# Input in four quarters between the first weight chunks, constants behind it, and three products of a cleared tile ahead

## The chip, the core and the metric

One core of a Trainium2 chip runs the kernel. The time is device time in microseconds (us). TensorE (PE) multiplies and transposes, VectorE (DVE) and ScalarE (ACT) work elementwise and move results out of PSUM, GpSimd (POOL) does elementwise work and issues some transfers, SyncE (SP) issues most of them. PEld in a row is PE's load of stationary operands.

## What is computed

256 tokens of 1024 features pass two layers of a first block and one layer of a second. The opening, on which the change works, is the first feed-forward half of the first layer:

```python
def _swiglu(x, w_in, w_out):
    gate, up = jnp.split(x @ w_in, 2, axis=-1)
    return (jax.nn.silu(gate) * up) @ w_out

x = _layernorm(DEEPNORM_ALPHA * x + FFN_RES * _swiglu(x, ffn1_w_in[l], ffn1_w_out[l]), ln1_g[l], ln1_b[l])
```

Behind it follow a mixer with three branches (differential attention, a state-space scan with a convolution, stick-breaking attention), a second feed-forward half, and then, after both layers, a block with a delta rule, windowed attention and a routed mixture of 32 experts. All is float32.

## The kernel before, in words

**Numbers in two parts.** A float32 product is made of three products: every operand is split in a rounded high part and a low part (the rest), and `three` (L279 to L283) adds high by high, low by high and high by low. Weights come from memory in chunks of 128 x 1024 (512 KB), each in two transfers of 256 KB, through a ring of 12 raw slots. ACT rounds a chunk to its high part (`round_chunk`, L250 to L252), DVE takes the low part in place (`split_chunk`, L254 to L256). High parts have a ring of 6. PE counts chunks it is done with in `used`; SP's `load` (L245 to L248) and ACT's `tick_act` wait for that count.

**The opening.** SP asks for the identity, for all of x (1 MB, L3847), and then for the chunks in the order in which the layers use them. ACT's queue issues four small loads of parameter rows (`load_columns`, L868). POOL's queue issues the other constants (982 KB, L3906) at once, and POOL then waits for them. PE waits for identity and x, and turns x in four groups of four 128 x 128 transposes (`ToFeatures.pe`, L331), each group into one PSUM bank from 0 to 3. ACT rounds each group (L336), DVE takes its low part (L341): xT. Then PE transposes the parameter rows into bank 7 (`turn_pe`, L873); ACT makes SiLU and a copy of them (`turn_act`, L877 and L878). PE waits for both (`pieces.turned`, 2) before it enters the first layer. ACT rounds the first six chunks only behind `turn_act`, in its program order, and DVE splits them behind its four xT operations:

```python
        for kp in range(4):
            turn_x.act(act, kp, kp)
        pieces.turn_act(act)
        for n in range(NH):
            round_chunk(act, stream[n])
```

**The feed-forward half** is `Gated`, with 11 units of 256 hidden columns. A unit has four gate-and-up chunks (`G[u]`; 12 products of 512 columns each, `chunk_products`, banks 6 and 7 for unit 0, 4 and 5 for the others) and two down chunks (`Dn[u]`, L644, banks 0 to 3). PE's order: unit 0, then the first two chunks of unit 1, transposes of unit 0's hidden tile (L630), the other two chunks, the down products of unit 0, and so on. The stream's order is G[0] (chunks 0 to 3), G[1] (4 to 7), Dn[0] (8 and 9), G[2], Dn[1] and so on. ACT's order in unit 0: round chunks 6, 7 and 8 as PE gives back 0, 1 and 2, then both SiLUs (L711), then chunks 9 to 11. DVE splits the same chunks, and makes the gate products (L770) behind chunk 8. From the third unit on SP also issues one load of modulation weights per unit (L900), which POOL multiplies (L908 to L912). The norm behind the half reads rows that POOL loads (L948 and L949) as soon as PE has turned x; it and POOL's power need the constants first.

**Elsewhere** the change touches only semaphores: those of the scan (`Scan`) and of the delta rule, where a number of single counters each stand for one step of PE, of DVE or of POOL.

Of the kernel before, what the change touches and what calls it, by code (L numbers as in the profile page):

```python
# [34 lines left out]
P = 128  # L35
TT = 2
# [99 lines left out]
def build(nc, A, out, stop=99):  # L136
# [393 lines left out]

    class Gated:
# [64 lines left out]
        def sp(self, sp):  # L596
            for u in range(2):
                for c in self.G[u]:
                    load(sp, c)
            for c in self.Dn[0]:  # L600
                load(sp, c)

            def unit(u, i):
                for c in self.G[u] + self.Dn[u - 1]:
                    load(sp, c, i)
                if self.gap is not None and u < KT + 2:
                    self.gap.sp(sp, u - 2)
            self.all_units(sp, unit)
            for c in self.Dn[-1]:
                load(sp, c)  # L610
# [243 lines left out]
    class ModulationPieces:  # L854
# [16 lines left out]
        def turn_pe(self, pe):  # L871
            pe.wait_ge(self.rows_par, 64)
            pe.transpose(ps[:, 7, 0:72], self.rows, ident[0:72, 0:72]).then_inc(self.turned, 1)  # L873

        def turn_act(self, act):
            act.wait_ge(self.turned, 1)
            nc.scalar.activation(cols2[:, 0:KT], ps[:, 7, 0:KT], ACT.Silu)  # L877
            nc.scalar.copy(cols2[:, KT:72], ps[:, 7, KT:72]).then_inc(self.turned, 1)  # L878
# [506 lines left out]
    class Scan:  # L1385


        par, norm_par, pad, cw_turned, cw_done = sem("b_par"), sem("b_norm_par"), sem("b_pad"), sem("b_cw_turned"), sem("b_cw")
        dt_abs, dt_log, decay_done = sem("b_dt_abs"), sem("b_dt_log"), sem("b_decay")
        cum, cum_done, turned, xs_done, cb, cb_done = sem("b_cum"), sem("b_cum_done"), sem("b_turned"), sem("b_xs"), sem("b_cb"), sem("b_cb_done")  # L1390
        spread, seg = sem("b_spread"), sem("b_seg")
        exped, weighed, out_done, finished = sem("b_exped"), sem("b_weighed"), sem("b_out"), sem("b_finished")
        xdt_done, ready, dt_turned = sem("b_xdt"), sem("b_ready"), sem("b_dt_turned")
# [27 lines left out]

        def load(self, pool):
# [17 lines left out]
        def turn_steps(self, pe, b):  # L1440
            pe.wait_ge(evac_act, b.evac_act)
            for t in range(TT):
                ins = pe.transpose(ps[:, b.banks[1], t * HB:(t + 1) * HB], self.dtT[:, t * P:(t + 1) * P], ident[0:HB, 0:HB])
            ins.then_inc(self.dt_turned, 1)
# [5 lines left out]
        def dve_steps(self, dve, b):  # L1450
            dve.wait_ge(self.dt_turned, self.l + 1)
            nc.vector.tensor_copy(dt_raw, ps[:, b.banks[1], 0:TT * HB].rearrange("p (t h) -> p t h", t=TT)).then_inc(evac_dve, 1)

        def turn_taps(self, pe, bank):
            pe.wait_ge(self.par, (self.l + 1) * 80)
            pe.transpose(ps[:, bank, 0:self.N_PAR], self.raw, ident[0:self.N_PAR, 0:self.N_PAR]).then_inc(self.cw_turned, 1)

        def decays(self, pe, bank):
            pe.wait_ge(self.decay_done, self.l + 1)
            d = self.tab[:, 0:2, :].rearrange("p t h -> p (t h)")  # L1460
            pe.matmul(ps[:, bank, 0:2 * HB], const("upto"), d, start=True, stop=True)
            for t in range(TT):
                pe.matmul(ps[64 * t:64 * t + HB, bank, P:2 * P], self.tab[:, t, :], const("upto"), start=True, stop=True)
            pe.matmul(ps[:, bank, 2 * HB:3 * HB], const("ones"), self.tab[:, 0, :], start=True, stop=True).then_inc(self.cum, 1)

        def turn_x(self, pe, t):
# [4 lines left out]
            ins.then_inc(self.turned, 1)  # L1471

        def overlaps(self, pe):
# [6 lines left out]
            ins.then_inc(self.cb, 1)  # L1480
# [4 lines left out]
        def spread_table(self, pe, q):  # L1485
            if q == 0:
                pe.wait_ge(self.xs_done, (self.l + 1) * TT)
                pe.wait_ge(self.cum_done, self.l + 1)
# [24 lines left out]
        def act_taps(self, act, bank):  # L1513
            act.wait_ge(self.cw_turned, self.l + 1)
# [3 lines left out]
        def act_decay(self, act):  # L1518
            act.wait_ge(self.dt_abs, self.l + 1)
# [8 lines left out]
        def act_xs(self, act, t):  # L1528
            act.wait_ge(self.turned, self.l * TT + t + 1)
# [6 lines left out]
        def dve_decay(self, dve):  # L1536
# [4 lines left out]
            V.scalar_tensor_tensor(out=view(self.st, 0, TT, HB), in0=self.dtv, scalar=-1.0, in1=self.dtv, op0=ALU.mult, op1=ALU.max).then_inc(self.dt_abs, 1)  # L1541

        def dve_table(self, dve):
# [5 lines left out]
                                   op0=ALU.mult, op1=ALU.mult).then_inc(self.decay_done, 1)  # L1549

        def dve_cum(self, dve, bank):
            V = nc.vector
            dve.wait_ge(self.cum, self.l + 1)
# [4 lines left out]
            V.tensor_tensor(self.tab[:, 4, :], self.tab[:, 2, :], view_bank(bank, 3, HB)[:, 2, :], ALU.subtract).then_inc(self.cum_done, 1)  # L1558
# [13 lines left out]
        def dve_overlaps(self, dve):  # L1572
            V = nc.vector
            dve.wait_ge(self.cb, self.l + 1)
# [96 lines left out]
    class Mixer:  # L1671
# [47 lines left out]
        def pe(self, pe, before, norm):  # L1719
# [34 lines left out]
            for h in range(2 * len(third)):  # L1754
# [32 lines left out]
                elif h == 54:  # L1787
                    pe.wait_ge(scan.cum_done, self.l + 1)
# [349 lines left out]
    def ffn(l, w_in, w_out, gate, before, gap):  # L2138
# [9 lines left out]
        return Gated(UNITS, gate_up, down_rows, gate=gate, free=(pieces.copied, before.number) if before else None, gap=gap)  # L2148
# [276 lines left out]
    class DeltaRule:  # L2425
# [4 lines left out]
        par, pad, turned = sem("g_par"), sem("g_pad"), sem("g_turned")  # L2430
        pe_step, act_step, dve_step = sem("g_pe_step"), sem("g_act_step"), sem("g_dve_step")
# [5 lines left out]
        scaled2, split, splitT = (sem(f"g_{n}") for n in ("scaled2", "split", "splitT"))  # L2437
# [5 lines left out]
        mats, lt, masked, cleared, inverse = sem("g_mats"), sem("g_lt"), sem("g_masked"), sem("g_cleared"), sem("g_inverse")  # L2443
# [48 lines left out]
        def pool(self, pool):  # L2492
            nc.gpsimd.memset(xbc[:, :, 0:CONV - 1], 0.0).then_inc(self.pad, 1)
# [7 lines left out]
            self.multiply(nc.gpsimd, self.kd, self.k_, self.tab[:, 5, 0, :], 0).then_inc(self.scaled2, 1)  # L2501
# [3 lines left out]
            ins.then_inc(self.cleared, 1)  # L2505
# [188 lines left out]
        def act(self, act):  # L2694
# [18 lines left out]
            act.wait_ge(self.cleared, 1)  # L2713
# [79 lines left out]
        def dve(self, dve):  # L2793
# [6 lines left out]
            dve.wait_ge(self.scaled2, 1)  # L2800
# [90 lines left out]
    class Project:  # L2891
# [52 lines left out]
        def act(self, act):  # L2944
# [4 lines left out]
            act.wait_ge(delta.pad, 1)  # L2949
# [890 lines left out]
    in_par = sem("in_par")  # L3840
# [51 lines left out]
    def _(dve):  # L3892
        for kp in range(4):
            turn_x.dve(dve, kp, kp)
        for n in range(NH):
# [9 lines left out]
    def _(pool):  # L3905
        pool.dma_start(consts[:, P:N_CONSTS], A["shape_constants"][:, P:N_CONSTS]).then_inc(consts_par, 16)  # L3906
# [34 lines left out]
```

## Time and profile before

| | us |
|---|---|
| median of 3 runs | 2263.89 |
| lowest and highest | 2263.28, 2265.24 |
| span of the profiled execution | 2268.0 |
| its own time | not listed apart from the span |
| PE busy in it | 2207.9 |

The span goes from the first to the last instruction of one profiled execution; the runs were timed apart from it. In a timeline a row is: start, length, engine, line, operation, out<-in, count, and in brackets how long the engine stood idle before it and what ended that. Rows of PE overlap by the time a product takes to run out, so the distance of starts is what one costs.

### The profile page before, as it was taken

The page shows a single profiled execution, that of the slowest core. Times are in us where ns is not written, and L with a number is a line of the kernel's source. Part 1 is how long each engine was busy: PE and PEld are TensorE (multiplying, and loading weights), DVE is VectorE, ACT ScalarE, POOL GpSimd, SP SyncE. Part 2 cuts the span into 40 slices and gives each one's busy share as a digit, 9 for nine tenths or more (in the row PEclk, how much of TensorE's full clock was granted, in tenths as well). Part 3 has the DMA queues.
Part 4 walks back from the last instruction along what each step waited for, and adds up shares of the span by engine and source line. Part 5 has one row for each costly group of instructions (what it writes and reads, how often), then busy time and mean ns, then how long its engine had stood idle before and what let it go on. Part 6 is the DMA issues. An engine that isn't in the chain of part 4 may idle for free.

```text
span 2268.0 us, 33371 instructions
## 1 busy us (share of the span) xinstructions
PE 2207.9 (97%) x12388; PEld 1862.2 (82%) x12388; DVE 1621.7 (72%) x2101; ACT 1161.0 (51%) x1720; POOL 364.9 (16%) x177
## 2 busy tenths in 40 slices
PE   7999999999999999999999999999988998999999
PEld 6888898878888888888988788788887987887777
DVE  5776676688767767766766798677687635658997
ACT  4445465575454444445555654444455515447875
POOL 1541000000025513511000000144202300000000
PEclk9999999999999999999999999999989877999999
DMA  9765644344667658756543345587542005559996
GB/s 307 232 229 165 206 146 135 118 149 140 203 213 238 227 170 262 231 185 204 158 141 122 120 158 186 169 262 237 185 145 76 3 6 164 188 189 320 360 360 220
DMA packets 320169, 426.92 MB, mean 188 GB/s; under 512 B 28192, under 2 KB 220080, under 8 KB 320032
## 3 DMA queue, kind: packets, MB, share of 16 engines
q1 hardware_dynamic: 315904, 412.45, 56.0%
q0 software_dynamic: 4016, 12.63, 2.1%
q8 instruction: 84, 1.38, 0.2%
q14 instruction: 53, 0.43, 0.1%
q10 hardware_dynamic: 112, 0.04, 0.0%
HBM read 423.97 MB, written 1.05 MB: 187 GB/s over the span
## 4 chain that ended last, share of the span: by engine, by line
PE 89%; DVE 6%; issue 1%; ACT 1%; DMA 1%; DVEq 1%; POOL 1%; SPq 0%; POOLq 0%; ACTq 0%
PE ps L281 20%; PE ps L283 20%; PE ps L282 20%; PE ps L644 10%; PE ps L3670 4%; DVE lo L256 1%; DVE room L1369 1%; PE ps L1284 1%; PE ps L630 1%; PE ps L331 1%; POOL lo L270 1%; PE ps L1126 1%; PE ps L2597 1%; PE ps L2581 1%; PE ps L2591 0%
## 5 line engine op out<-in xcount | busy, mean ns | idle before, releaser
L256 DVE TENSOR_TENSOR lo<-raw,hi 128x1024 fp32r<-128x1024 f32 (+1 forms) x727 | 1003.2, 1399 | 361.9 <-ACT hi L252 353.8
L252 ACT CAST hi<-raw 128x1024 fp32r<-128x1024 f32 (+1 forms) x737 | 766.2, 1048 | 581.2 <-PE ps L283 437.8
L281 PE MATMUL ps<-hi,xT_hi 128*128 128x512 f32 x1392 | 555.0, 399 | 5.9 <-issue 4.4
L283 PE MATMUL ps<-hi,xT_lo 128*128 128x512 f32 x1392 | 543.3, 390 | 0.0
L282 PE MATMUL ps<-lo,xT_hi 128*128 128x512 f32 x1392 | 542.5, 390 | 0.0
L281 PEld LDWEIGHTS ps<-hi,xT_hi 128*128 128x128 f32 x1392 | 262.8, 189 | 58.1 <-issue 6.0
L283 PEld LDWEIGHTS ps<-hi,xT_lo 128*128 128x128 f32 x1392 | 262.5, 189 | 56.0
L282 PEld LDWEIGHTS ps<-lo,xT_hi 128*128 128x128 f32 x1392 | 263.0, 189 | 50.4
L910 POOL TENSOR_SCALAR room<-room,vecs 128x1536 f32<-128x1536 f32 x28 | 133.3, 4762 | 233.7 <-DMA room<-in_w_ada 233.7
L281 PE MATMUL ps<-xT_hi,hi 128*128 128x256 f32 (+1 forms) x560 | 164.7, 294 | 0.9 <-DVE xT_lo L2350 0.9
L283 PE MATMUL ps<-xT_hi,lo 128*128 128x256 f32 (+1 forms) x560 | 159.4, 285 | 0.0
L282 PE MATMUL ps<-xT_lo,hi 128*128 128x256 f32 (+1 forms) x560 | 159.4, 285 | 0.0
L644 PE MATMUL ps<-hi,hidT_hi 128*128 128x512 f32 x352 | 137.6, 391 | 0.0
L644 PE MATMUL ps<-hi,hidT_lo 128*128 128x512 f32 x352 | 137.3, 390 | 0.0
L644 PE MATMUL ps<-lo,hidT_hi 128*128 128x512 f32 x352 | 137.0, 389 | 0.0
L281 PEld LDWEIGHTS ps<-xT_hi,hi 128*128 128x128 f32 (+1 forms) x560 | 106.9, 191 | 5.7 <-issue 5.0
L282 PEld LDWEIGHTS ps<-xT_lo,hi 128*128 128x128 f32 (+1 forms) x560 | 106.9, 191 | 0.4
L283 PEld LDWEIGHTS ps<-xT_hi,lo 128*128 128x128 f32 (+1 forms) x560 | 106.7, 190 | 0.3
L912 POOL TENSOR_TENSOR room<-room 128x1536 f32<-128x1536 f32 x28 | 103.0, 3679 | 8.1 <-issue 4.7
L281 PE MATMUL ps<-hi,brT_hi 128*128 128x512 f32 x224 | 90.5, 404 | 1.7 <-DVE brT_lo L341 1.7
L283 PE MATMUL ps<-hi,brT_lo 128*128 128x512 f32 x224 | 89.1, 398 | 0.0
L282 PE MATMUL ps<-lo,brT_hi 128*128 128x512 f32 x224 | 89.0, 397 | 0.0
(546 smaller groups left out, 3156.6 us busy)
## 6 DMA issues: line engine op xcount, KB each, us to landing
raw<-in_w_mix_in SPq DMA_DIRECT2D x368, 256.0 KB, 2.9
raw<-in_ffn_w_in SPq DMA_DIRECT2D x352, 256.0 KB, 3.3
raw<-in_ffn_w_out SPq DMA_DIRECT2D x176, 256.0 KB, 2.9
raw<-in_w_gate SPq DMA_DIRECT2D x128, 256.0 KB, 4.9
raw<-in_w_up SPq DMA_DIRECT2D x128, 256.0 KB, 6.6
raw<-in_w_down SPq DMA_DIRECT2D x128, 256.0 KB, 5.5
room<-in_w_ada SPq DMA_DIRECT2D x32, 768.0 KB, 6.4
raw<-in_w_branch SPq DMA_DIRECT2D x96, 256.0 KB, 2.9
```

What stands on the lines that cost most here:

```text
L252: nc.scalar.copy(hi[c.hi_slot][:, 0:c.cols], raw[c.slot][:, 0:c.cols]).then_inc(rounded, 1)
L256: nc.vector.tensor_tensor(lo[c.slot][:, 0:c.cols], raw[c.slot][:, 0:c.cols], hi[c.hi_slot][:, 0:c.cols], ALU.subtract).then_inc(split, 1)
L270: nc.gpsimd.tensor_tensor(lo[c.slot][:, 0:c.cols], raw[c.slot][:, 0:c.cols], hi[c.hi_slot][:, 0:c.cols], ALU.subtract).then_inc(split, 1)
L281: pe.matmul(out, a[0], b[0], start=start, stop=False)
L282: pe.matmul(out, a[0], b[1], start=False, stop=False)
L283: return pe.matmul(out, a[1], b[0], start=False, stop=stop)
L331: ins = pe.transpose(ps[:, bank, at:at + P], self.src[:, t, k * P:(k + 1) * P], ident)
L630: ins = pe.transpose(ps[:, 6 + t, k * P:(k + 1) * P], hid[:, t, k * P:(k + 1) * P], ident)
L644: ins = pe.matmul(ps[:, 2 * t + half, :], a[p], w[q][:, cols], start=first and n == 0, stop=False, skip_group_check=True)
L910: nc.gpsimd.tensor_scalar(self.rows(k), self.rows(k), cols2[:, k:k + 1], None, ALU.mult)
L912: nc.gpsimd.tensor_tensor(pieces.acc, pieces.acc, self.rows(k), ALU.add).then_inc(pieces.multiplied, 1)
L3670: ins = pe.matmul(ps[:, self.sums(tile) + half, :], a[p], w[q][:, cols], start=first and n == 0, stop=False, skip_group_check=True)
```

## The change

x comes in four quarters of 256 columns (256 KB each), with a semaphore for each, and the SP queue carries one whole weight chunk behind each quarter. PE starts each group of transposes when its quarter is there. ACT and DVE round and split the chunk behind each group. The transposed parameter rows go to bank 5 instead of 7, and PE's wait for ACT's reading of them stands before unit 1 (`free`) instead of before the first layer. POOL issues the constants when the last quarter has landed. At the very start DVE clears 512 columns of `hidden`, and PE multiplies them three times into bank 7 (plain float32, results not used). Eleven single semaphores are merged into three counters of steps of one engine; five semaphores are new.

```diff
     class Gated:
...
         def sp(self, sp):
-            for u in range(2):
-                for c in self.G[u]:
+            for c in self.G[0]:
+                if c.n >= WITH_X:
                     load(sp, c)
+            for c in self.G[1]:
+                load(sp, c)
...
         def turn_pe(self, pe):
             pe.wait_ge(self.rows_par, 64)
-            pe.transpose(ps[:, 7, 0:72], self.rows, ident[0:72, 0:72]).then_inc(self.turned, 1)
+            pe.transpose(ps[:, 5, 0:72], self.rows, ident[0:72, 0:72]).then_inc(self.turned, 1)
...
-        return Gated(UNITS, gate_up, down_rows, gate=gate, free=(pieces.copied, before.number) if before else None, gap=gap)
+        return Gated(UNITS, gate_up, down_rows, gate=gate, free=(pieces.copied, before.number) if before else (pieces.turned, 2) if l == 0 and gap is not None and gap.first == 0 else None, gap=gap)
...
     def _(sp):
         sp.dma_start(ident, A["shape_constants"][:, 0:P]).then_inc(in_par, 16)
-        sp.dma_start(x[:], A["x"].rearrange("b (t p) d -> p (b t) d", p=P)).then_inc(in_par, 16)
+        for kp in range(4):
+            cols = slice(kp * 2 * P, (kp + 1) * 2 * P)
+            sp.dma_start(x[:, :, cols], A["x"].rearrange("b (t p) d -> p (b t) d", p=P)[:, :, cols]).then_inc(x_par[kp], 16)
+            load(sp, stream[kp])
...
     def _(pe):
         pe.sem_inc(used, NS)
-        pe.wait_ge(in_par, 32)
+        pe.wait_ge(warm_set, 1)
+        for n in range(WARM):
+            pe.matmul(ps[:, 7, :], warm[:, 0:P], warm, start=True, stop=True)
+        pe.wait_ge(in_par, 16)
         for kp in range(4):
+            pe.wait_ge(x_par[kp], 16)
             turn_x.pe(pe, kp, kp)
         pieces.turn_pe(pe)
-        pe.wait_ge(pieces.turned, 2)
...
         for kp in range(4):
             turn_x.act(act, kp, kp)
+            round_chunk(act, stream[kp])
         pieces.turn_act(act)
-        for n in range(NH):
+        for n in range(4, NH):
             round_chunk(act, stream[n])
...
     def _(dve):
+        nc.vector.memset(warm, 0.0).then_inc(warm_set, 1)
         for kp in range(4):
             turn_x.dve(dve, kp, kp)
-        for n in range(NH):
+            split_chunk(dve, stream[kp])
+        for n in range(4, NH):
             split_chunk(dve, stream[n])
...
     def _(pool):
+        pool.wait_ge(x_par[3], 16)
         pool.dma_start(consts[:, P:N_CONSTS], A["shape_constants"][:, P:N_CONSTS]).then_inc(consts_par, 16)
```

One of the merged waits stands for the others, which have the same form:

```diff
         def decays(self, pe, bank):
-            pe.wait_ge(self.decay_done, self.l + 1)
+            pe.wait_ge(self.dve_step, self.after_dve(self.DECAY))
```

## Rows read from the trace of the kernel before

**Rows 1.** The page: span, busy time, the chain by engine.

```profile
span 2268.0 us, 33371 instructions
...
PE 2207.9 (97%) x12388; PEld 1862.2 (82%) x12388; DVE 1621.7 (72%) x2101; ACT 1161.0 (51%) x1720; POOL 364.9 (16%) x177
...
PE 89%; DVE 6%; issue 1%; ACT 1%; DMA 1%; DVEq 1%; POOL 1%; SPq 0%; POOLq 0%; ACTq 0%
```

**Rows 2.** Timeline of all engines, 0 to 17 us.

```profile
0.74 0.39 SPq L3846 DMA_DIRECT2D consts<-in_shape_constants  x1
1.18 0.43 SPq L3847 DMA_DIRECT2D x<-in_x  x1
...
1.66 13.38 SPq L248 DMA_DIRECT2D raw<-in_ffn_w_in  x16
...
8.33 3.68 PE L331 MATMUL ps<-consts,x 128*128 128x128 f32 x16 [8.33 <-DMA x<-in_x]
...
11.80 0.33 PE L873 MATMUL ps<-consts,room 72*128 72x72 f32 x1
...
12.65 1.28 ACT L877 ACT_TABLE_LOAD   x1
12.66 0.69 DVE L341 TENSOR_TENSOR xT_lo<-ps,xT_hi 128x512 fp32r<-128x512 f32 x1 [0.16 <-ACT xT_hi L336]
...
14.11 4.84 ACT L252 CAST hi<-raw 128x1024 fp32r<-128x1024 f32 x5
...
15.20 5.76 DVE L256 TENSOR_TENSOR lo<-raw,hi 128x1024 fp32r<-128x1024 f32 x5 [1.84 <-ACT hi L252]
...
16.53 0.77 PE L281 MATMUL ps<-hi,xT_hi 128*128 128x512 f32 x1 [4.40 <-issue]
```

**Rows 3.** Same timeline: products of unit 0 and the first SiLU.

```profile
21.33 0.40 PE L283 MATMUL ps<-hi,xT_lo 128*128 128x512 f32 x1
...
29.51 0.39 PE L283 MATMUL ps<-hi,xT_lo 128*128 128x512 f32 x1
...
29.94 0.66 ACT L711 ACTIVATE hidden<-ps 128x256 f32<-128x256 f32 x2 [1.67 <-PE ps L283]
```

**Rows 4.** Chain of waits in order of time: start, us, what.

```profile
41.25 5.45 PE ps L644 x24
...
175.66 5.44 PE ps L644 x24
```

**Rows 5.** DMA issues, whole span: count, KB, median us to landing.

```profile
raw<-in_ffn_w_out SPq DMA_DIRECT2D x176, 256.0 KB, 2.9
```

**Rows 6.** DMA issues of the stretch 0 to 40 us.

```profile
x<-in_x SPq DMA_DIRECT2D x1, 1024.0 KB, 7.1
consts<-in_shape_constants POOLq DMA_DIRECT2D x1, 982.0 KB, 8.3
...
ln_par<-in_ln_g POOLq DMA_DIRECT2D x1, 512.0 KB, 6.7
```

**Rows 7.** Stretches: busy us per engine, PEclk, DMA share, GB/s.

```profile
4.00:8.00 4.00, 0.00 (x0) 0.00 (x0) 0.00 (x0) 0.00 (x0) 0.00 (x0) 1.00 1.04 421
9.00:16.00 7.00, 3.13 (x16) 2.82 (x14) 3.56 (x5) 5.68 (x9) 1.07 (x2) 1.00 1.10 351
```

**Rows 8.** ACT's timeline: chunks 5 and 8.

```profile
21.18 1.05 ACT L252 CAST hi<-raw 128x1024 fp32r<-128x1024 f32 x1 [2.24 <-DMA raw<-in_ffn_w_in]
...
27.22 1.05 ACT L252 CAST hi<-raw 128x1024 fp32r<-128x1024 f32 x1 [1.67 <-PE ps L283]
```

**Rows 9.** Stretches of 1 us, PE alone: busy, PEclk, DMA share, GB/s.

```profile
1753.00:1754.00 1.00, 0.12 (x5) 1.00 0.00 0
...
1755.00:1756.00 1.00, 0.00 (x0) 0.62 0.00 0
1756.00:1757.00 1.00, 0.63 (x12) 0.50 0.00 0
...
1762.00:1763.00 1.00, 1.00 (x38) 0.96 0.00 0
```

More of the change, by code:

```diff
@@ L872, in turn_pe @@
             pe.wait_ge(self.rows_par, 64)
-            pe.transpose(ps[:, 7, 0:72], self.rows, ident[0:72, 0:72]).then_inc(self.turned, 1)
+            pe.transpose(ps[:, 5, 0:72], self.rows, ident[0:72, 0:72]).then_inc(self.turned, 1)
         def turn_act(self, act):
             act.wait_ge(self.turned, 1)
-            nc.scalar.activation(cols2[:, 0:KT], ps[:, 7, 0:KT], ACT.Silu)
-            nc.scalar.copy(cols2[:, KT:72], ps[:, 7, KT:72]).then_inc(self.turned, 1)
+            nc.scalar.activation(cols2[:, 0:KT], ps[:, 5, 0:KT], ACT.Silu)
+            nc.scalar.copy(cols2[:, KT:72], ps[:, 5, KT:72]).then_inc(self.turned, 1)
     pieces = ModulationPieces()
@@ L1420, in nth, with after_pe, after_dve @@
             return self.l * self.QUADS + q + 1
+        def after_pe(self, step):
+            return self.l * self.PE_STEPS + step
+        def after_dve(self, step):
+            return self.l * self.DVE_STEPS + step
         def load(self, pool):
@@ L1463, in decays @@
                 pe.matmul(ps[64 * t:64 * t + HB, bank, P:2 * P], self.tab[:, t, :], const("upto"), start=True, stop=True)
-            pe.matmul(ps[:, bank, 2 * HB:3 * HB], const("ones"), self.tab[:, 0, :], start=True, stop=True).then_inc(self.cum, 1)
+            pe.matmul(ps[:, bank, 2 * HB:3 * HB], const("ones"), self.tab[:, 0, :], start=True, stop=True).then_inc(self.pe_step, 1)
         def turn_x(self, pe, t):
@@ L1470, in turn_x @@
                 ins = pe.transpose(ps[:, 2 * t + c // 4, (c % 4) * P:(c % 4 + 1) * P], self.conv[:, c, t * P:(t + 1) * P], ident)
-            ins.then_inc(self.turned, 1)
+            ins.then_inc(self.pe_step, 1)
         def overlaps(self, pe):
@@ L1540, in dve_decay @@
             dve.drain()
-            V.scalar_tensor_tensor(out=view(self.st, 0, TT, HB), in0=self.dtv, scalar=-1.0, in1=self.dtv, op0=ALU.mult, op1=ALU.max).then_inc(self.dt_abs, 1)
+            V.scalar_tensor_tensor(out=view(self.st, 0, TT, HB), in0=self.dtv, scalar=-1.0, in1=self.dtv, op0=ALU.mult, op1=ALU.max).then_inc(self.dve_step, 1)
         def dve_table(self, dve):
@@ L2425, in build @@
     class DeltaRule:
[L2430 to L2431 removed]
+        par, turned = sem("g_par"), sem("g_turned")
+        pe_step, act_step, dve_step, pool_step = sem("g_pe_step"), sem("g_act_step"), sem("g_dve_step"), sem("g_pool_step")
+        PAD, SCALED, CLEARED = 1, 2, 3
         CW_TURNED, CUM = 1, 2
@@ L2436, in build @@
         AB_ABS, TOKEN1, DECAY, CUMS, UNIT_K, BETA_K, UNIT_Q, DECAYED_Q = 1, 2, 3, 4, 5, 6, 7, 8
-        scaled2, split, splitT = (sem(f"g_{n}") for n in ("scaled2", "split", "splitT"))
+        split, splitT = (sem(f"g_{n}") for n in ("split", "splitT"))
         SPLIT_K, SPLIT_KB, SPLIT_Q, SPLIT_QG = 1, 2, 3, 4
@@ L2504, in pool @@
                 ins = nc.gpsimd.memset(self.Tt[e][:, :, 0:HD2], 0.0)
-            ins.then_inc(self.cleared, 1)
+            ins.then_inc(self.pool_step, 1)
             window.pool_norm(pool)
@@ L2712, in act @@
             slots = lambda ap: ap.rearrange("p (s n) -> p s n", n=HD2)
-            act.wait_ge(self.cleared, 1)
+            act.wait_ge(self.pool_step, self.CLEARED)
             for e in range(2):
@@ L3838, in build @@
     SECOND = [(mod_mix, proj_2, delta, out_2, mod_ffn, experts)]
-    in_par = sem("in_par")
+    in_par, warm_set = sem("in_par"), sem("warm_set")
+    x_par = [sem(f"x_par{kp}") for kp in range(4)]
+    warm = hidden[:, 0:512]
     stored = sem("stored")
```

46 lines of the change are left out of this document (24 added, 22 removed).

## The prediction, made before the changed kernel was built or run

> **What bounds the kernel now.** I read the page first. TensorE (PE) is busy 2207.9 of 2268.0 us and holds 89% of the chain that ended last [rows 1]; so an edit pays only where PE stands still or runs at its lower clock. The change works on the opening, so the second view is the timeline of the first 17 us [rows 2]. There the reader should see one string with nothing beside it: x is asked for at 1.18, lands at 8.33, and only then come 16 transposes (3.68 us, 0.23 each) and the transpose of the parameter rows, up to 12.13. ScalarE (ACT), done with its four casts, loads a table at 12.65 (1.28), does SiLU and copy of the parameter rows, and touches the first weight chunk at 14.11, though five chunks then go through back to back, so they had long landed. VectorE (DVE) takes the low part from 15.20, and PE multiplies at 16.53, after 4.4 us of standing still.
>
> The third view is PE's own rows in the first unit, 48 products of 512 columns [rows 3]. The first eleven, from 16.53 to 21.33, start 0.436 us apart on the mean (512 columns in 0.427 us is 1.2 GHz). From the twelfth, at 21.33, to the 48th, at 29.51, it is 36 steps of 0.227, near 2.4 GHz. The clock column reads 1.00 all through this stretch, so here I go by the spacing. The low level costs 11 x 0.2 = 2.2 us. The last product ends at 29.9, SiLU starts at 29.94. That moment is what I forecast anew; behind it the units follow one another every 16.8 us, the down product of the ninth ending at 181 [rows 4].
>
> **Landing.** The SP queue now carries the identity, then four times (quarter of x, 256 KB; chunk, two transfers of 256 KB). A transfer of 256 KB with nothing ahead of it lands after 2.9 us [rows 5], so quarter 0 is there at 1.18 + 2.9 = 4.1. Behind it the rate decides. The stretch 9 to 16 us, almost all such weights, moved 351 GB/s; 4 to 8 us, with x and the constants in longer runs, 421 [rows 7]. A quarter of x has runs of 1 KB like the weights, so I take 351: 786 KB per step are 2.24 us, and quarter 3 lands at 4.1 + 3 x 2.24 = 10.8. Bounds: at 421 GB/s 9.7; at SP's pace when its queue was full, 13.38 us for 16 issues [rows 2], nine further issues of 0.84 give 11.6, and I allow 12.5 for 16 DMA engines out of step.
>
> The Trainium skill, page "DMA: Bandwidth & Descriptors", section "Rules for kernel authors", speaks against this edit: full bandwidth wants at least 1 MiB per transfer, and x was just that. Here transfers of 256 KB kept 351 GB/s because the next was already queued, so I charge the rate, no fixed price per piece.
>
> **PE.** "Worked off in turn" holds for ACT and DVE. In PE's program all four groups of transposes and the parameter rows still stand ahead of the first product. So products start at 10.8 + 4 x 0.23 + 0.33 = 12.1 instead of 16.5: 4.4 us earlier. Their data is ready: quarter 0 is turned at 5.0, chunk 0 lands at 5.6, cast (1.05) [rows 8] to 6.7, low part (1.2) to 7.9. Chunk 3 lands at 12.3, is split by 14.8, and is wanted behind 36 products, after 20.3. Cover 4 us at the least, 5 us for the first.
>
> **Three products of a cleared tile.** No such form is in the trace. The nearest is the plain f32 transpose, 0.23 us per 128 columns [rows 2]; 512 columns make 0.92, three 2.8 us. DVE's clearing is bounded by nothing and by its 0.69 us operation of the same width [rows 2]. With a start near 0.75, as the queues have [rows 2], PE is done by 4.2, about when quarter 0 lands. Their direct price is between nothing and 1 us on quarter 0, covered by the wait for quarter 3.
>
> What they can buy is the clock. Rows on it [rows 9]: with PE empty from 1753.1 to 1756.4 the clock fell to 0.5 at 1755.6; dense work from 1756.4 saw it back at 1762.0, after 5.7 us. In the opening it rose 4.4 to 4.8 us after the first product (between the eleventh and the twelfth), and 3.7 us of dense transposes before that (8.33 to 12.0) had not sufficed or had not lasted. After the cleared tile, PE has one group of 0.92 us in every 2.24 until quarter 3: more than half empty for 6 us. So I take the clock as low when products start, with the dense stretch counted from quarter 3 at 10.8 and the rise after 4.4 us, as in this opening, at 15.2. From 12.1 to 15.2 run 7.3 products of 0.427, a loss of 7.3 x 0.2 = 1.5. Bounds: nothing, and with 5.7 us a rise at 16.5 and a loss of 2.1.
>
> **The sum.** 12.1 + 48 x 0.227 (10.9) + 1.5 + 0.17 for the last one's tail = 24.6 for the end of the unit. Against 29.9 that is 5.3 us.
>
> **What the shift meets.** (a) *Constants and POOL.* The 982 KB start when quarter 3 has landed; POOL waits for them, so the two loads of 512 KB [rows 6] also start later, near 18. Their first readers are the first norm and the mixer, behind the last unit and so beyond 181 us [rows 4]: cost nothing, cover over 150 us. But they now share the engines with chunks 4 to 9. ACT casts chunk 8 before the first SiLU [rows 8], and DVE splits it before the first gate product; PE waits for that hidden tile after chunks 4 and 5, at 24.6 + 5.4 = 30.0. Bytes up to chunk 8 with the constants are 6.9 MB, with all of the norm's rows 7.9; from 0.37 MB at 4.1 on, at 351, that is 22.6 to 25.6. Cast, split and gates (1.05 + 1.2 + 0.8) end at 25.7 to 28.7. Cover at least 1.3 us. (b) *The wait for the parameter rows.* ACT does table, SiLU and copy behind chunk 3, to about 15.5; PE waits for them ahead of unit 1 at 24.6, with 9 us to spare; bank 5 is free until then. Queued behind it on ACT are chunks 4 and 5, which land later anyhow. POOL's next work behind its loads, the first modulation product, waits for a load that SP issues behind chunk 15. (c) *Counters.* The merged semaphores count steps of one engine in its own order, so every wait is for the same instruction: nothing. (d) *The rest.* SP's ring loads, the modulation loads and POOL's products wait on PE's progress, and move with it. Later falls of the clock may come earlier or later against the work; the three runs of before, 2263.3 to 2265.2, bound this at about 1 us either way.
>
> The sum is made in the profiled execution, whose span is 2268.0 (no other time of it is given), 4.1 us or 0.18% above the median of 2263.89. 5.3 us are taken off the median: **2258.6 us**.
>
> **Rivals.** *Clock up at the first product* (chance 0.25). The cleared tile raises the clock and the transposes keep it. Then the transposes halve (products from 11.5) and no product is slow: 11.5 + 10.9 + 0.2 = 22.6, a gain of 7.3, 2256.6 us; the hidden tile of (a) would then be wanted at 28.0 and could cost 0.7 of it. For it: dense work raised the clock there and in the opening. Against: 3 us of empty PE were enough for it to fall [rows 9]. By the Trainium skill, page "TensorE: Matmul & The Clock Gate", section "What's actually happening", the throttled state is the default and activity releases it; by that rule the early products would help, and the trace agrees on the rise and not yet on whether scattered transposes hold it.
>
> *Late quarter, late clock* (0.25). Quarter 3 at 12.0, products at 13.3, the rise 5.7 us after 12.0: 4.4 us, 10.3 products, loss 2.1. End 26.4, gain 3.5, 2260.4 us. That is less than 0.2% (4.5 us), about what a measurement of this kernel can tell from no change. For it: transfers in the crowded queue took 6.7 to 8.3 us [rows 6]. Against: the rate of [rows 7].
>
> *Pieces in series: slower* (0.03). Place: the SP queue from quarter 0 to quarter 3. If each piece paid its own 2.9 us [rows 5], nine more would land at 4.1 + 26 = 30, products at 31, and the kernel would lose 14 us. It decides from 1.25 us a piece (quarter 3 at 15.4, no gain); slower by 0.2% from 1.75. Against: 16 issues in 13.38 us [rows 2]. The Trainium skill's page on DMA, named above, would lean this way; the measured rate leans against it.
>
> **The numbers.** The forecast has 0.45, with gains from 4.2 to 6.6; rivals 0.25, 0.25 and 0.03; 0.02 is left for what I don't see. Faster by over 0.2%: 0.40 of the forecast's 0.45 and all of the first rival make 0.65. Slower: 0.04. Same: 0.31. The range leaves out the top of the first rival and the bottom of the second: gains from 1.7 to 8.0 us, 2255.9 to 2262.2.
>
> **What would show it.** In the profile after: quarters landing (first transpose of each group) near 4.1, 6.4, 8.6, 10.8; the first product at 12.1; the spacing of products changing from 0.43 to 0.23 at 15.2 (at once for the first rival); first SiLU at 24.6; no idle PE ahead of the first transpose of the hidden tile; equal distances from there to the end. Wrong would be: a first product later than 14, a stop of PE at unit 1, or a shift at 25 us that the span does not show.

## The result, and the profile after

The changed kernel takes 2262.20 us (median of 20 runs, 2260.94 to 2264.00), beside 2266.44 for the kernel before, run with it on the same chip (20 runs, 2263.28 to 2270.57). The ratio is 0.9982, 95% interval 0.9976 to 0.9989: 4.2 us (0.18%) faster, 2.5 to 5.4 by the interval. The three runs of before on which the forecast stood are the lowest, the third and the sixth of the 20.

The timeline of the kernel after, 0 to 27 us, all engines:

```profile
1.18 0.43 SPq L3863 DMA_DIRECT2D x<-in_x  x1
...
1.45 5.49 PE L3883 MATMUL ps<-hidden 128*128 128x512 f32 x6 [1.45 <-DVE hidden L3914]
...
6.73 1.01 PE L331 MATMUL ps<-consts,x 128*128 128x128 f32 x4
...
8.22 0.66 PE L331 MATMUL ps<-consts,x 128*128 128x128 f32 x4 [0.47 <-DMA x<-in_x]
...
9.35 1.23 DVE L256 TENSOR_TENSOR lo<-raw,hi 128x1024 fp32r<-128x1024 f32 x1 [0.25 <-ACT hi L252]
...
10.44 0.66 PE L331 MATMUL ps<-consts,x 128*128 128x128 f32 x4 [1.56 <-DMA x<-in_x]
...
12.70 1.12 PE L331 MATMUL ps<-consts,x 128*128 128x128 f32 x4 [1.60 <-DMA x<-in_x]
12.95 0.71 POOL L3930 DMA_DIRECT2D consts<-in_shape_constants  x1 [12.51 <-DMA x<-in_x]
...
13.68 0.78 PE L281 MATMUL ps<-hi,xT_hi 128*128 128x512 f32 x1
...
17.67 0.46 PE L281 MATMUL ps<-hi,xT_hi 128*128 128x512 f32 x1
...
17.97 0.40 PE L282 MATMUL ps<-lo,xT_hi 128*128 128x512 f32 x1
18.20 0.39 PE L283 MATMUL ps<-hi,xT_lo 128*128 128x512 f32 x1
...
24.07 1.06 ACT L252 CAST hi<-raw 128x1024 fp32r<-128x1024 f32 x1 [0.36 <-PE ps L283]
...
26.79 0.66 ACT L715 ACTIVATE hidden<-ps 128x256 f32<-128x256 f32 x2 [1.66 <-PE ps L283]
```

The reader should see four groups of transposes, each ended by "<-DMA x" except the first, which the cleared products held up to 6.73. Chunk 0 is split by 10.6, and still the first product stands at 13.68, behind the fourth group. Products are 0.43 us apart until 17.67 (the low level of the clock), then 0.23 (the high one). SiLU starts at 26.79, where it was 29.94 [rows 3]: the opening gains 3.15 us. Behind it PE waits for nothing: chunk 8 is cast at 24.07 as PE gives back its buffer ("<-PE"), not on a DMA.

The chain of waits after, in order of time, at the first and the ninth down products:

```profile
38.11 5.44 PE ps L648 x24
...
172.45 5.44 PE ps L648 x24
```

Beside 41.25 and 175.66 [rows 4] that is 3.14 and 3.21 earlier, and at the last feed-forward half (down products at 1619.54 beside 1622.77) still 3.23. The profiled spans differ by 6.4 us (2268.0 and 2261.6). The other 3 us lie behind 1640 us, where the clock falls after a stop of PE. Two stretches of 4 us there, first of a kernel with the opening of before (merged counters alone, below), then of the kernel after; columns as in [rows 7]:

```profile
1654.00:1658.00 4.00, 0.00 (x0) 0.00 (x0) 3.13 (x7) 2.90 (x4) 0.93 (x2) 0.84 0.37 118
1666.00:1670.00 4.00, 4.00 (x32) 4.00 (x32) 3.92 (x5) 1.05 (x1) 0.00 (x0) 0.88 0.14 33
```

```profile
1654.00:1658.00 4.00, 2.16 (x9) 1.76 (x10) 3.17 (x10) 1.15 (x2) 0.63 (x2) 0.50 0.00 0
1666.00:1670.00 4.00, 4.00 (x36) 4.00 (x35) 3.73 (x10) 1.21 (x2) 0.00 (x0) 1.00 0.71 177
```

And the second stretch of the kernel before:

```profile
1666.00:1670.00 4.00, 4.00 (x21) 4.00 (x20) 3.93 (x5) 0.69 (x1) 0.00 (x0) 0.51 0.00 0
```

With the same opening and the same work, the granted clock at 1666 was 0.51 in one execution and 0.88 in another; PE did 21 operations in the one and 32 in the other. The profiled execution of before was also a long one. Where the time of a profiled execution is on record, it is 1.75 us above the span (2263.35 and 2261.6 for the kernel after, 2267.45 and 2265.7 for counters alone); by that its 2268.0 belongs to some 2269.8 (an estimate), near the slowest of its 20 runs. So what the span shows beyond 3.2 us is told here as this scatter and not as the change's.

### The profile page after: what moved, and what is told of

Same layout as the page of the kernel before. It is cut to its first block, busy times and chain, and to the rows that moved or that the text cites. A ratio compares the mean times of both kernels' runs of the same rounds, so it can differ in the third digit from the quotient of the medians.

```text
span 2261.6 us, 33389 instructions
## 1 busy us (share of the span) xinstructions
PE 2207.9 (98%) x12394; PEld 1857.9 (82%) x12394; DVE 1628.1 (72%) x2102; ACT 1160.2 (51%) x1720; POOL 365.6 (16%) x177
## 4 chain that ended last, share of the span: by engine, by line
PE 89%; DVE 6%; issue 1%; ACT 1%; DVEq 1%; POOL 1%; DMA 1%; SPq 0%; POOLq 0%; ACTq 0%
PE ps L281 20%; PE ps L283 20%; PE ps L282 20%; PE ps L648 10%; PE ps L3682 4%; DVE lo L256 2%; DVE room L1373 1%; PE ps L1288 1%; PE ps L634 1%; PE ps L331 1%; PE ps L1130 1%; PE ps L2609 1%; PE ps L2593 0%; PE ps L2603 0%; POOL lo L270 0%
## 5 line engine op out<-in xcount | busy, mean ns | idle before, releaser
L916 POOL TENSOR_TENSOR room<-room 128x1536 f32<-128x1536 f32 x28 | 107.7, 3847 | 8.1 <-issue 4.7
```

The source lines that it names most:

```text
L916: nc.gpsimd.tensor_tensor(pieces.acc, pieces.acc, self.rows(k), ALU.add).then_inc(pieces.multiplied, 1)
```

## The experiments

The table has all runs. "Down products" is the start of the first down products in the chain of waits, before at 41.25, less in each kernel; it is one profiled execution, and holds within 0.3 us up to 1620 us in each. Medians of before, run alongside, were 2266.0 to 2266.4.

| kernel | median us | ratio to before, interval | down products earlier by |
|---|---|---|---|
| changed | 2262.20 | 0.9982 (0.9976, 0.9989) | 3.14 |
| no cleared products | 2261.57 | 0.9983 (0.9973, 0.9992) | 3.77 |
| x whole | 2260.06 | 0.9973 (0.9962, 0.9984) | 6.49 |
| constants first | 2265.44 | 0.9996 (0.9986, 1.0005) | 2.36 |
| first products in turn | 2261.91 | 0.9980 (0.9970, 0.9990) | 5.91 |
| quarters sooner | 2260.96 | 0.9978 (0.9969, 0.9988) | 6.80 |
| cleared products between | 2264.29 | 0.9989 (0.9980, 0.9998) | 2.78 |
| x whole, constants last | 2258.02 | 0.9961 (0.9948, 0.9975) | 7.76 |
| order of casts alone | 2262.16 | 0.9981 (0.9972, 0.9990) | 5.41 |
| x whole, no cleared | 2259.23 | 0.9971 (0.9961, 0.9980) | 6.97 |
| parameter rows later | 2261.45 (one run) | | 4.07 |
| quarters unbroken | 2262.05 | 0.9982 (0.9972, 0.9992) | 5.00 |
| counters alone | 2267.01 | 1.0001 (0.9991, 1.0011) | -0.09 |

The columns don't agree closely. Gains by the medians are between 1.75 us smaller (quarters sooner, 5.05 beside 6.80) and 1.1 us larger (changed, 4.24 beside 3.14) than the last column. Two kernels whose medians are closer than that are told apart below by their openings, one execution each, and not by their times.

### Do the cleared products pay?

The changed kernel without them:

```diff
-        pe.wait_ge(warm_set, 1)
-        for n in range(WARM):
-            pe.matmul(ps[:, 7, :], warm[:, 0:P], warm, start=True, stop=True)
...
-        nc.vector.memset(warm, 0.0).then_inc(warm_set, 1)
```

> Leaves out the three products of a cleared tile and DVE's clearing; everything else as changed. My theory: the transfers on the one SP queue land late (the 16 DMA engines drift apart, about 1.9 us behind the bytes), and the cleared products hide that for quarter 0 only. Then the first group of transposes starts at about 6.0, the fourth still at 12.7, the first product at 13.7 to 13.8, and the first SiLU within 0.4 us of 26.8; total within 0.1% of the changed kernel. Rival 1: the cleared products hold the whole chain back (they run to 6.73): then the first product comes before 13.0. Rival 2: they pay by raising the clock: then the first SiLU comes after 27.5.

The groups started at 5.16, 7.89, 10.27 and 12.54, the first product at 13.52, and products were 0.23 apart from 16.63. SiLU came at 26.17, 0.62 sooner than with them, a little outside the 0.4 of the expectation. So in the changed kernel they buy nothing. Whether they cost the 0.62 isn't shown, as landings alone scatter by more from execution to execution (below, at quarter 0). This run also shows when the first group starts with nothing in PE's way: at 5.16, not 4.1.

With x in one transfer, the transposes follow each other without a pause. There the question was put again, with this edit and that of the run "x whole" (below) together:

> x in one transfer, the four chunks and then the constants behind it, and no products of the cleared tile. Theory (the cleared products pay only where the transposes follow them without a pause, as they do when x is whole): without them the 16 transposes run at the low clock, 3.3 to 3.7 us instead of 1.94, the first product comes at 12.5 to 13.0 instead of 11.31, and the first products are partly 0.43 us apart; PE is 5.0 to 6.0 us ahead of the kernel before at 25 us, not 7.40. Rival (they never pay; x lands at about 7.5 in either case and the early transposes alone bring the clock up): first product within 0.3 us of 11.31, and 7.0 to 7.5 ahead at 25 us.

PE's rows of that kernel:

```profile
7.05 3.47 PE L331 MATMUL ps<-consts,x 128*128 128x128 f32 x16 [7.05 <-DMA x<-in_x]
...
11.02 0.50 PE L281 MATMUL ps<-hi,xT_hi 128*128 128x512 f32 x1 [0.43 <-DVE lo L256]
11.36 0.40 PE L282 MATMUL ps<-lo,xT_hi 128*128 128x512 f32 x1
11.60 0.39 PE L283 MATMUL ps<-hi,xT_lo 128*128 128x512 f32 x1
```

My theory fell, the rival held (first product 0.29 from 11.31; PE 7.7 us ahead at 25 us, a little above its 7.0 to 7.5). The transposes run at the low level (3.47 us), but behind 3.47 us of them and 0.43 of standing still, products are 0.23 apart from the second on. The cleared products pay in neither form.

They were then put between the groups as well, to hold the clock up:

```diff
             turn_x.pe(pe, kp, kp)
+            if kp < 3:
+                for n in range(3):
+                    pe.matmul(ps[:, 7, :], warm[:, 0:P], warm, start=True, stop=True)
```

> Three more products of the cleared tile behind each of the first three groups of transposes; the rest as changed. My theory: the low clock at the first products costs 9 products 0.2 us each; with PE kept busy the clock stays up from 7.6, the first product still comes at 13.7, all products stand 0.23 apart, first SiLU at 24.8, PE 5.1 us ahead of before at 60 us. Rival 1: zeros don't keep the clock up: products still 0.43 apart until 17.7, 3.1 us ahead. Rival 2: the extra products delay the fourth group to 14: 1 us less than that.

PE's rows:

```profile
12.92 2.74 PE L3890 MATMUL ps<-hidden 128*128 128x512 f32 x6
...
15.50 0.60 PE L331 MATMUL ps<-consts,x 128*128 128x128 f32 x4
...
15.96 0.48 PE L281 MATMUL ps<-hi,xT_hi 128*128 128x512 f32 x1
...
16.28 0.39 PE L282 MATMUL ps<-lo,xT_hi 128*128 128x512 f32 x1
```

The clock held: no product ran at the low level. But three products are six instructions and 2.74 us even at the high level, longer than the gap they fill, and the fourth group came at 15.50 instead of 12.70. PE stood 0.36 us behind the changed kernel at the down products, so the second rival, the delay, is what happened, and more of it than it said.

### What do the quarters cost?

x again in one transfer, ahead of the four chunks; all else as changed:

```diff
-        for kp in range(4):
-            cols = slice(kp * 2 * P, (kp + 1) * 2 * P)
-            sp.dma_start(x[:, :, cols], A["x"].rearrange("b (t p) d -> p (b t) d", p=P)[:, :, cols]).then_inc(x_par[kp], 16)
-            load(sp, stream[kp])
+        sp.dma_start(x[:], A["x"].rearrange("b (t p) d -> p (b t) d", p=P)).then_inc(x_par[3], 16)
+        for kp in range(4):
+            load(sp, stream[kp])
...
-            pe.wait_ge(x_par[kp], 16)
+            pe.wait_ge(x_par[3], 16)
```

> x in one transfer again, the four chunks behind it, the rest as changed (cast of a chunk behind each group, constants behind x, cleared products first). My theory: what counts for the first product is how many bytes stand ahead of the last of x, as PE turns all four groups first: x needs 1.15 MB instead of 2.7, so it lands at about 8.2 (where quarter 1 landed), 16 transposes at the low clock take 3.7 us, first product at 12.2, that is 1.5 us earlier than in the changed kernel; first SiLU 25.3 to 26.1 as the low clock lasts longer against the products. Rival: the quarters pay because ACT and DVE start sooner: then the first product comes at 13.7 or later.

x was there at 7.58, the first product came at 11.31, both sooner than the theory had them (8.2 and 12.2), and products were 0.23 apart from 11.64. At 25 us PE was 7.40 ahead of before. Then the constants, now asked for at 7.73 and moved between the chunks, took some back:

```profile
24.69 2.18 ACT L252 CAST hi<-raw 128x1024 fp32r<-128x1024 f32 x2 [3.19 <-DMA raw<-in_ffn_w_in]
...
28.52 0.77 PE L634 MATMUL ps<-consts,hidden 128*128 128x128 f32 x4 [0.58 <-DVE hidden L774]
```

ACT stood 3.19 us for a chunk, and PE 0.58 before the hidden tile. Even so it is 3.35 us ahead of the changed kernel at the down products: in these executions, cutting x and putting chunks between its pieces costs as much as the whole change gains there (3.14).

The cost could lie in the pieces or in their place in the queue. In the next run the quarters stay, ahead of three of the chunks:

```diff
-        for kp in range(4):
-            cols = slice(kp * 2 * P, (kp + 1) * 2 * P)
...
-            load(sp, stream[kp])
+        quarter = lambda kp: slice(kp * 2 * P, (kp + 1) * 2 * P)
+        for kp, c in ((0, None), (1, 0), (2, None), (3, None)):
...
+            if c is not None:
+                load(sp, stream[c])
+        for c in range(1, 4):
+            load(sp, stream[c])
```

> The SP queue carries quarters 0 and 1, chunk 0, quarters 2 and 3, then chunks 1 to 3; the rest as changed. My theory: the first product waits for the bytes ahead of the last quarter, 1.7 MB instead of 2.7, so the fourth group starts at 9.7 (12.7 in the changed kernel) and the first product comes at about 11.1, with chunk 0 split at 10.6. At 60 us PE is 5.3 to 6.9 us ahead of the kernel before, against 3.15 for the changed kernel. Rival: landing of small pieces is slow whatever their order: fourth group within 1 us of 12.7.

The first product came at 10.49, at the high level from the next on, 8.0 us ahead at 25 us; chunk 8 was cast at 25.51 on a DMA, and PE gave 1.2 back. In another, all four quarters came first and then the chunks:

```diff
         for kp in range(4):
...
-            load(sp, stream[kp])
+        for kp in range(4):
+            load(sp, stream[kp])
```

> The changed kernel, but SP issues the four quarters of x one behind the other and then the four chunks. Theory (what the change loses is that three chunks stand ahead of quarter 3, not that x is in pieces): fourth group of transposes at 7.6 to 8.6, first product between 11.0 and 11.6 (bound by the low part of chunk 0), and PE 6.5 to 7.8 us ahead of the kernel before at 25 us, as with x whole (7.40). Rival (pieces themselves cost landing time, about 1 us each): fourth group at 10 or later, and less than 5.5 us ahead.

```profile
8.34 0.66 PE L331 MATMUL ps<-consts,x 128*128 128x128 f32 x4 [0.76 <-DMA x<-in_x]
8.84 0.23 PE L877 MATMUL ps<-consts,room 72*128 72x72 f32 x1
12.13 0.74 PE L281 MATMUL ps<-hi,xT_hi 128*128 128x512 f32 x1 [3.06 <-DVE lo L256]
...
15.65 0.39 PE L283 MATMUL ps<-hi,xT_lo 128*128 128x512 f32 x1
```

Quarter 3 landed where the theory had it, but chunk 0 came later (cast at 9.77 on a DMA, 8.95 with x whole). The first product stood 3.06 us for it and came at 12.13, not at 11.0 to 11.6, and behind that pause the clock was low: eight products at 0.43. PE was 5.0 us ahead at 25 us, where the theory had 6.5 to 7.8. Between them the two runs say that the place in the queue decides, of quarter 3 for the transposes and of chunk 0 for the first product. Four quarters landed 0.8 to 1.3 us later than the whole in the three kernels with the constants behind it (transposes at 7.05, 7.20, 7.58), with the same bytes ahead. Why stays open; landings scatter nearly as much between executions (below).

The other half of the question is PE's program order. In one run PE does chunk 0's products before the fourth group:

```diff
-                gate_up(0, None)
+                gate_up(0, None, range(1 if self.nth == 1 else 0, 4))
...
-        for kp in range(4):
+        for kp in range(3):
             pe.wait_ge(x_par[kp], 16)
             turn_x.pe(pe, kp, kp)
+        layers[0].ffn1.chunk_products(pe, 0, None, 0, (0, 1))
+        pe.wait_ge(x_par[3], 16)
+        turn_x.pe(pe, 3, 3)
```

> PE takes the products of chunk 0 behind the third group of transposes, and the fourth group and the parameter rows behind them; the rest as changed. My theory: PE's own order makes the first product wait for quarter 3, so it now comes at 11.1 (third group done; chunk 0 is split at 10.6), and the first SiLU at 25.0 if the clock comes back near 14.5, or at 26.4 if it comes back at 17.8 as in the changed kernel. Rival: ACT and DVE, not quarter 3, set the pace: then the second chunk's products wait and the first SiLU stays within 0.3 us of 26.8.

```profile
9.57 0.66 PE L331 MATMUL ps<-consts,x 128*128 128x128 f32 x4 [1.42 <-DMA x<-in_x]
...
10.60 0.53 PE L281 MATMUL ps<-hi,xT_hi 128*128 128x512 f32 x1 [0.37 <-DVE lo L256]
...
14.34 0.40 PE L281 MATMUL ps<-hi,xT_hi 128*128 128x512 f32 x1
```

The first product moved from 13.68 to 10.60, and 2.77 us came of it at the down products. So the prediction's remark on PE's order is shown, and its price roughly: the third group came at 9.57, 0.87 sooner than in the changed kernel, which an edit behind that group can't have done. With the third group in its old place the expectation had 11.1 for the first product. The medians (2261.91 and 2262.20) don't show the price.

### Which part carries the gain, and where do the constants belong?

With three edits together (x whole, POOL's wait before the constants taken out, no cleared products), what is left of the change in the opening is the order of casts and splits and the parameter rows' bank and wait:

> One part of the change alone: x in one transfer, constants at once as before, no cleared products; only the casts and splits of the first four chunks stand behind the groups of transposes, and the parameter rows behind chunk 3. My theory: this carries the gain: x lands at 8.3 as before, transposes end at 12.0, first product at 12.4 to 12.7 instead of 16.5, PE 3.0 to 5.0 us ahead at 60 us. Rival: quarters, constants or cleared products carry it: less than 1.5 us ahead.

```profile
8.62 3.27 PE L331 MATMUL ps<-consts,x 128*128 128x128 f32 x16 [8.62 <-DMA x<-in_x]
...
11.73 0.23 PE L877 MATMUL ps<-consts,room 72*128 72x72 f32 x1
...
13.32 0.50 PE L281 MATMUL ps<-hi,xT_hi 128*128 128x512 f32 x1 [1.36 <-DVE lo L256]
...
13.66 0.40 PE L282 MATMUL ps<-lo,xT_hi 128*128 128x512 f32 x1
```

x was there at 8.62, near the 8.33 of before. The first product came at 13.32, later than the 12.4 to 12.7 expected (ACT still stood 0.63 us for chunk 0) and 3.21 sooner than before, and products were 0.23 apart from 13.66. PE is 5.41 us ahead at the down products, where the whole change is 3.14 ahead. Of the 5.41, 3.21 is the earlier first product. The other 2.2 is the clock, and that part hangs on the execution as well: the transpose of the parameter rows, which ends the transposes, took 0.23 us here and 0.33 in before [rows 2], and with the very opening of before it took 0.23 in another execution (counters alone, below). By time the two kernels are the same (2262.16 and 2262.20). So the order of casts alone is shown to carry the change's gain; that it carries more is seen in the profiled executions only.

Constants behind x on top of it (the run "x whole, no cleared") make 6.97, and the quarters between the chunks bring that down to 3.77 (the run with no cleared products).

The constants alone, asked for at once in the changed kernel:

```diff
-        pool.wait_ge(x_par[3], 16)
         pool.dma_start(consts[:, P:N_CONSTS], A["shape_constants"][:, P:N_CONSTS]).then_inc(consts_par, 16)
```

> POOL asks for the constants at once, as before the change; the rest as changed. My theory: 1.0 MB shares the engines with the quarters, so quarter 3 lands 1.5 to 2.8 us later (14.2 to 15.5), the first product at 15.2 to 16.5, the first SiLU at 28 to 29.5. Rival: the constants only fill what the SP queue leaves free at the start: then the fourth group of transposes starts within 0.5 us of 12.7.

They delay the fourth group to 14.03, a little less than the theory's 14.2 to 15.5, and cost 0.8 us at the down products (3.2 by the medians).

With x whole, the constants between the chunks were suspected of PE's stop, so they were put behind chunk 9:

```diff
-        pool.wait_ge(x_par[3], 16)
+        pool.wait_ge(full[9], 32)
```

> x in one transfer, and POOL asks for the constants only when chunk 9 has landed; the rest as changed. With x whole alone PE was 7.4 us ahead of before at 25 us, but chunk 8 landed late behind the constants, and PE stood 0.6 us before the hidden tile: 6.5 us ahead at 60. My theory: without the constants in the stream ACT casts chunk 8 before 24, and the 7.4 us stay (7.2 to 7.8 at 60 us). Rival: ACT's order, not the landing, holds the first SiLU: 6.5 us ahead as before.

```profile
7.20 1.94 PE L331 MATMUL ps<-consts,x 128*128 128x128 f32 x16 [1.28 <-DMA x<-in_x]
...
20.50 1.05 ACT L252 CAST hi<-raw 128x1024 fp32r<-128x1024 f32 x1 [0.31 <-DMA raw<-in_ffn_w_out]
...
22.16 0.66 ACT L715 ACTIVATE hidden<-ps 128x256 f32<-128x256 f32 x2 [0.61 <-PE ps L283]
```

Chunk 8 is cast some 5 us sooner than in "x whole" (there the second of the two at 24.69), PE no longer stops, and all 7.8 us are kept. At 2258.02 us (five runs, 2257.85 to 2259.78) it beats both kernels: its interval, up to 0.9975, ends below the changed kernel's, from 0.9976.

### Why is quarter 0 late, and do the counters matter?

Without cleared products, ACT's four small loads (36 KB together) were issued behind its first cast:

```diff
-        pieces.load_columns(act)
         for kp in range(4):
             turn_x.act(act, kp, kp)
+            if kp == 0:
+                pieces.load_columns(act)
```

> The changed kernel without the cleared products (as in the run of that name), and ScalarE's four small loads of parameter rows issued behind the cast of the first group instead of at the start. Theory (quarter 0 is late because 256 KB in 1 KB runs at the kernel's start, with the transfers behind it already moving, simply take that long): the first group starts at 5.1 to 5.2 as without this edit, and the other groups within 0.2 us of 7.89, 10.27 and 12.54. Rival (the small loads, which share the engines at that moment, hold it up): first group at 4.5 or sooner, the others sooner by as much. Either way PE's transpose of the parameter rows may wait for their later landing.

```profile
4.25 1.09 PE L331 MATMUL ps<-consts,x 128*128 128x128 f32 x4 [4.25 <-DMA x<-in_x]
7.42 1.11 PE L331 MATMUL ps<-consts,x 128*128 128x128 f32 x4 [2.07 <-DMA x<-in_x]
...
12.03 1.12 PE L331 MATMUL ps<-consts,x 128*128 128x128 f32 x4 [1.35 <-DMA x<-in_x]
```

The first group came 0.91 us sooner than without this edit, the others 0.47 to 0.71, as the rival had it. But that is not enough to blame the small loads, for landings move nearly as much between executions in which those loads are issued at the start. Quarter 0 took 2.9 us from issue to landing in this run; with the loads early it took 3.8 in the changed kernel, 3.2 in "cleared products between" and 3.0 in "quarters sooner". The first and the last of these three:

```profile
x<-in_x SPq DMA_DIRECT2D x1, 256.0 KB, 3.8
```

```profile
x<-in_x SPq DMA_DIRECT2D x1, 256.0 KB, 3.0
```

Quarter 3 shows in POOL's request for the constants behind it. It stands at 12.95 in the changed kernel and at 12.27 in this run, but also, with the loads early, at 12.28 in "cleared products between":

```profile
12.28 0.71 POOL L3933 DMA_DIRECT2D consts<-in_shape_constants  x1 [11.84 <-DMA x<-in_x]
```

So the effect of the small loads isn't shown. (The edit also lets ACT load its table at 0.73 instead of 2.47.)

Last, the merged semaphores alone: every part of the change shown in the first diff ahead was undone, among them

```diff
-    WITH_X, WARM = 4, 3
+    WITH_X, WARM = 0, 3
...
-            round_chunk(act, stream[kp])
...
-        for n in range(4, NH):
+        for n in range(NH):
```

> The opening of the kernel before, with only the merged semaphores of the mixers. Theory (every wait is for the same instruction): PE's products stand within 0.1 us of the kernel before up to 1640 us, and the ratio is 1.000 within 0.001. Rival (merged counters change when an engine is let go, in either direction): a step of over 0.3 us in the mixer stretches and a ratio off by more than 0.001.

The down products stand within 0.1 us of before at 41 and at 1623 us, and the ratio is 1.0001, within 0.1% either way. No cost or gain of the counters is seen. Two of PE's rows bear on the clock:

```profile
11.62 0.23 PE L877 MATMUL ps<-consts,room 72*128 72x72 f32 x1
...
16.30 0.77 PE L281 MATMUL ps<-hi,xT_hi 128*128 128x512 f32 x1 [4.45 <-issue]
```

Here the transposes ended at the high level, and after 4.45 us of standing still the first products were slow all the same, as in before.

## Why the prediction was wrong, by its own steps

The mechanism was right as far as it names PE's order, the low clock and what the shift meets; the sizes were too good. Forecast were 5.3 us in the opening, measured are 3.15.

**Landing: the step that failed.** Bytes came as figured, pieces did not land with them. The stretches of the kernel after, columns as above:

```profile
0.00:6.34 6.34, 4.89 (x6) 2.06 (x7) 0.48 (x1) 1.28 (x1) 0.19 (x4) 1.00 0.61 184
0.00:8.22 8.22, 6.29 (x11) 2.72 (x11) 0.48 (x1) 1.72 (x2) 0.19 (x4) 1.00 0.71 216
8.22:10.44 2.22, 0.66 (x4) 0.42 (x5) 1.78 (x2) 2.22 (x4) 0.00 (x0) 1.00 1.08 367
10.44:12.70 2.26, 0.66 (x4) 0.42 (x5) 2.26 (x4) 1.67 (x3) 0.00 (x0) 0.62 1.10 351
```

By 6.34 us, which is 4.1 + 2.24 and so the time I gave quarter 1, 184 GB/s had moved 1.17 MB, just what identity, quarter 0, chunk 0 and quarter 1 come to (1.15 MB, with ACT's rows). But its transposes started at 8.22, 1.9 us later; by then 216 GB/s had moved 1.78 MB, so some 0.6 MB of the pieces behind it. From there the steps were 2.22 and 2.26, as the 2.24 of the forecast. So the rate held and the offset was wrong, in two terms of about equal size. The 2.9 us from issue to landing are the median of 176 loads all along the kernel [rows 5], which does not say what stood ahead of each; quarter 0 took 3.8 here and landed at 5.0 instead of 4.1. And the step from quarter 0 to quarter 1 was 3.2 us instead of 2.24. Quarter 3 was there at 12.70 instead of 10.8, outside even my upper bound of 12.5. Why a piece lands so long after its bytes could have passed stays open. The Trainium skill, page "DMA: Bandwidth & Descriptors", section "Queues, rings and completion order", states that a transfer is split over up to 16 engines, each taking turns between the queues that have work for it, and that completion does not follow the order of one queue. By that a piece can be late for a small load on another queue; no run here shows that it was, as quarter 0 took 2.9 us with ACT's loads later and 3.0 to 3.8 in executions with them early.

**PE.** That four groups stand ahead of the first product was right, and decided: 13.68 follows quarter 3 by 0.98 (I had 1.25). In the run with the first products in turn this order is worth 2.77 us. Covers for chunks 0 and 3 held: no product waits for a low part.

**Three products of a cleared tile: mis-sized.** I took 2.8 us from the transposes; each product is two instructions in the trace (x6), 5.49 us in all. They held the first group to 6.73, past quarter 0, and SiLU came at most 0.6 later for it, as quarter 3 covers them. That they buy nothing here was forecast, for the reason given: PE stands 1.56 and 1.60 us before the last two groups, and the fourth runs at the low level again (1.12 us beside 0.66).

**The clock: mis-sized a little.** The rise came at 17.67, 4.97 us behind quarter 3 (forecast 4.4, bound 5.7), with nine to ten products at the low level: 1.9 us instead of 1.5. One of its readings is off: the fall put at 1755.6 was near 1755.2, as the stretch from 1755 to 1756 shows 0.62 on the mean of 1.00 and 0.50 [rows 9]. The sum doesn't use it. In all, 1.58 for the first product (quarter 3 late by 1.9, the string behind it 0.27 shorter), 0.4 for the clock and 0.15 for the first product's longer step make up the 2.15 that are missing.

**What the shift meets.** (a), (b) and (c) held: chunk 8 is ready, PE does not stop at unit 1, the counters are neutral. For chunk 8 it was close: without the cleared products, 0.62 us sooner at SiLU, its cast already ended a wait for a DMA (23.85), and with x whole PE stopped. The rest moves as said, to within 0.1 us up to 1640. The bound of 1 us for later falls of the clock was too small: the profiled executions differ by 3 us there.

**The base.** The forecast was taken off 2263.89. Alongside the changed kernel, before took 2266.44. Of the 3.6 us between 2258.6 and 2262.2, the base is 2.55; the gain by medians, 4.2 for 5.3, is the other 1.1. The 0.65 on "faster by over 0.2%" did not come in: the measured 0.18% lies just under it, with 0.2% inside its interval.

**The rivals.** "Late quarter, late clock" is what happened: quarter 3 at 12.70 (it said 12.0), the first product at 13.68 (13.3), the rise at 17.67 (17.7), gain 3.15 (3.5). That the rise fits is luck: it was 12.0 + 5.7 and came as 12.70 + 4.97. "Clock up at the first product" did not happen here, where PE stood still between the groups; with x whole it did. "Pieces in series" is excluded: the steps are 2.2 to 3.2 us for three transfers, at most 1.1 a piece.

## What to carry to other kernels

Before a load is cut so that work may start on its first piece, look in the consumer's program for what stands ahead of that work: here PE wanted the last piece first, so the cut only put three chunks ahead of it. Take the landing of a piece at a kernel's start from transfers in a queue as full as its own, not from rate plus the median of a whole kernel, and leave room for scatter: quarter 3 landed 0.7 to 0.8 us apart in executions with the same loads. And undo the parts of a change one by one: here the reordered casts alone gave the whole gain by time, and in the profiled openings more than the whole, with the quarters and perhaps the cleared products taking some of it back.

## What the runs showed that I had not expected

- A plain f32 product of 512 columns is two instructions and costs, by the distance of starts, 0.86 us at the high level (2.58 for three, 12.92 to 15.50 in "cleared products between") and about 1.76 at the low one (5.28 for three, 1.45 to 6.73 in the changed kernel); a rounded one costs 0.23 and 0.43.
- PE standing still for 1.36 us (order of casts alone) and 1.72 us (x whole, constants last) left the first products at the high level from the second on; 3.06 us (quarters unbroken) and 4.45 us (counters alone) left them at the low one. In all four the transposes had ended at the high level (0.23 us for the parameter rows). In before they ended at the low one (0.33) [rows 2], so what it lost on its first eleven products is not shown to be the work of its stop of 4.4 us alone.
- x in one transfer with the constants behind it landed at 7.05, 7.20 and 7.58 in three kernels, with them at once at 8.23, 8.33 and 8.62.
